# ScalarE's counts of the top-k search placed behind its copies of the transposed blocks

## What was changed

In each item ScalarE's counts for VectorE's stage at place 1 move from place 1 to place 2, behind the copy of the first half of the transposed block, and those for the stage at place 2 move to place 3, behind the copy of the second half. The order on the other engines, the instructions and their number stay the same.

```diff
@@ -1598,21 +1598,22 @@
                     act_sample(act, n - 2)
                 if n >= 4:
                     act_tile(act, n - 4)
-                act_stage(act, n, 1)
             if p == 2:
                 for use in MISC_AT.get(n, ()):
                     act_misc(act, use)
                 if n:
                     act_transposed(act, n - 1, 0)
-                act_stage(act, n, 2)
+                act_stage(act, n, 1)
                 if n == QIS_STEP:
                     act_idx_samples(act)
                 if n == MIX_STEP:
                     act_mix_a(act)
                 if n == B_FIRST:
                     act_sample_copies(act)
-            if p == 3 and n:
-                act_transposed(act, n - 1, 1)
+            if p == 3:
+                if n:
+                    act_transposed(act, n - 1, 1)
+                act_stage(act, n, 2)
             for m in range(KC):
                 if place == sq_place(m):
                     act.wait_ge(h_out_a, m + 1)
```

## The computation

```python
score = jnp.einsum('bqhs,bqh->bqs', jax.nn.relu(s), wi) * IDX_SCALE
score = jnp.where(causal[None], score, -jnp.inf)
_, sel = lax.top_k(score, n_sel)                       # 256 keys of each query
...
a = probs(q1, k1) - lam * probs(q2, k2)                # differential attention
o = jnp.einsum('bhqs,bshd->bqhd', a, v)
```

## Baseline

| | before |
|---|---|
| time, median of 3 runs | 1870.06 us (1867.92 to 1870.63) |
| time of the profiled execution | 1866.3 us |
| its span in the profile | 1864.6 us |
| TensorE busy | 1709.3 us (92%) |
| VectorE busy | 1070.0 us (57%) |
| ScalarE busy | 640.6 us (34%) |
| ScalarE's counts (L1259) | 93, of 1004 ns in the mean, 93.3 us |
| first and last count start | 499.3 us, 730.3 us |

### One profiled run, no edit

The page is one execution under the profiler, slowest core; times in us unless marked ns, Lnnn a source line. Parts: engine busy times, 40 slices in busy tenths (PEclk is TensorE's granted clock), DMA queues, the critical chain, the costliest instruction groups (busy, mean ns, idle before and its releaser), DMA issues.

```text
span 1864.6 us, 26374 instructions
## 1 busy us (share of the span) xinstructions
PE 1709.3 (92%) x9381; PEld 1404.3 (75%) x9381; DVE 1070.0 (57%) x2338; ACT 640.6 (34%) x1191; POOL 212.1 (11%) x356
## 2 busy tenths in 40 slices
PE   6989998997988897999999999799999999997893
PEld 5988897963445454666566569799999999997893
DVE  6456765285988888683333333545555555564544
ACT  5343443353465475232222222332222222225321
POOL 1000000122212212228223000000000000000000
PEclk9999999998989899899999999899999999999996
DMA  5331121331323223223222123021222122121012
GB/s 185 113 102 57 58 86 69 110 116 52 119 66 106 82 88 123 95 74 103 82 74 88 57 79 128 34 80 69 68 78 68 67 72 75 67 99 42 23 35 93
DMA packets 50220, 153.11 MB, mean 82 GB/s; under 512 B 9456, under 2 KB 12528, under 8 KB 50112
## 3 DMA queue, kind: packets, MB, share of 16 engines
q1 hardware_dynamic: 35248, 116.13, 18.1%
q0 software_dynamic: 14864, 35.60, 6.1%
HBM read 141.92 MB, written 9.76 MB: 81 GB/s over the span
## 4 chain that ended last, share of the span: by engine, by line
PE 59%; issue 12%; DVE 7%; ACT 2%; DMA 1%; POOL 1%; POOLq 1%; DVEq 0%; ACTq 0%
PE ps L1912 20%; PE ps L767 17%; PE ps L2013 9%; PE ps L1433 2%; PE ps L1447 2%; PE ps L1459 1%; PE ps L1405 1%; DVE junk_b L1203 1%; PE ps L1393 1%; PE ps L2179 1%; PE ps L1079 1%; DVE Pb_b L1639 1%; DVE SC L1111 1%; ACT act_junk L1259 1%; POOLq L1824 1%
## 5 line engine op out<-in xcount | busy, mean ns | idle before, releaser
L538 DVE TENSOR_TENSOR wl<-wr,wh 128x1024 fp32r<-128x1024 f32 x136 | 166.3, 1225 | 260.5 <-ACT wh L531 259.1
L531 ACT ACTIVATE wh<-wr 128x1024 fp32r<-128x1024 f32 x136 | 143.8, 1059 | 432.7 <-PE ps L1912 195.9
L767 PE MATMUL ps<-x_a,wr 128*128 128x384 f32 x704 | 275.6, 525 | 6.5 <-DVE x_a L1777 4.7
L1912 PE MATMUL ps<-xh_b,wh 128*128 128x336 f32 x832 | 265.1, 319 | 7.8 <-DVE xl_b L637 4.0
L1912 PE MATMUL ps<-xl_b,wh 128*128 128x336 f32 x832 | 265.7, 319 | 0.0
L1912 PE MATMUL ps<-xh_b,wl 128*128 128x336 f32 x832 | 264.1, 317 | 0.0
L767 PEld LDWEIGHTS ps<-x_a,wr 128*128 128x128 f32 x704 | 131.7, 203 | 85.9 <-issue 30.1
L1912 PEld LDWEIGHTS ps<-xh_b,wh 128*128 128x128 f32 x832 | 158.0, 190 | 9.5 <-DVE wl L538 4.4
L1912 PEld LDWEIGHTS ps<-xh_b,wl 128*128 128x128 f32 x832 | 158.1, 190 | 0.0
L1912 PEld LDWEIGHTS ps<-xl_b,wh 128*128 128x128 f32 x832 | 157.8, 190 | 0.0
L1510 ACT ACTIVATE Pb_b<-Pb_b,tiny 128x512 f32<-128x512 f32 (+5 forms) x72 | 69.9, 971 | 241.1 <-DVE tiny L1656 241.1
(11 more groups left out here) (365 smaller groups left out, 3202.9 us busy)
## 6 DMA issues: line engine op xcount, KB each, us to landing
wr<-in_weights SPq DMA_DIRECT2D x202, 512.0 KB, 3.3
pages<-in_d_pages POOLq DMA_DIRECT2D x128, 128.0 KB, 2.4
out_y<-TN SPq DMA_DIRECT2D x8, 528.0 KB, 2.7
pages<-in_c_pages POOLq DMA_DIRECT2D x128, 32.0 KB, 2.1
H<-in_xT SPq DMA_DIRECT2D x8, 336.0 KB, 9.2
H<-in_xT POOLq DMA_DIRECT2D x8, 336.0 KB, 5.7
H<-in_xT SPq DMA_DIRECT2D x8, 192.0 KB, 5.4
H<-in_xT POOLq DMA_DIRECT2D x8, 192.0 KB, 5.1
```

The costliest lines, as they stand in the source:

```text
L531: nc.scalar.activation(wh[:, slot], wr[:, slot], ACT.Copy).then_inc(w_hi, 1)
L538: nc.vector.tensor_tensor(wl[:, slot], wr[:, slot], wh[:, slot].bitcast(f32), ALU.subtract).then_inc(w_lo, 1)
L767: last = nc.tensor.matmul(out[:, cols], w, x, start=j == 0, stop=j == count - 1)
L1912: last = nc.tensor.matmul(bank(first_bank + c)[:, 0:CB], w, x, start=k == 0 and t == 0, stop=k == KC - 1 and t == 2)
```

## Forecast, written ahead of the run

In the second search TensorE and VectorE were taken as both mostly busy, handing work to each other, with VectorE setting the pace elsewhere. 17 us lost against 6 us credited gave about 10 us slower: 1880 us, range 1862 to 1893.

## Measured

Run time went up by 0.77%.

The changed kernel takes 1883.42 us (median of 4 runs, 1881.27 to 1883.88) against 1868.99 us before (4 runs): 1.0077 times as long, interval 1.0059 to 1.0094, so 14.4 us slower.

What follows compares the result with a forecast made beforehand.

Steps and rivals of the forecast that it cites:

- the first set's delay: In the second search, counts queued behind a copy go straight onto VectorE's path; an item's later counts have slack.
- The loss: VectorE's 13 waits for counts in the second search: each about 1.3 us longer, 17 us in all.
- the two items that were priced beforehand: Two second-search items where counts wait for transposes and a copy: 0.8 us later in one, 1.7 us in the other.
- the gain: TensorE gets first copies some 3 us earlier in the second search; about half its 12.4 us of waits, 6 us, credited.
- The strongest other outcome that was named: TensorE's copy waits bound most second-search items: 12.4 us off against some 5 us of copies, near 1862 us; faster 0.24.

## Looking back

### Why the kernel became slower, and why the prediction held

The main cause: VectorE begins each bit of the search by taking up ScalarE's counts of the bit before, and already waited for them in 13 of 31 bits; the change put the first of an item's two sets of counts behind TensorE's transposes and a copy, so this wait went from 14.8 to 32.5 us. VectorE sets the pace of the stretch from the first count to the last (as busy as before, its waits making up the rest), so the wait lengthened it by 13.6 us of the 15.0 us by which the profiled executions differ. Moving only the first set gave the whole loss (1.0078 times the time before, the full change 1.0077); moving only the second gave none (1.0005). And a mere ScalarE copy of 0.62 us put ahead of the first sets made VectorE wait 0.67 us longer in the item where it was read, and the kernel 1.0055 times as long.

That the first set's delay would go onto VectorE's path and the second's would not was forecast, and the traces bear it out set by set. Second sets start 0.03 us after their candidates with and without the change and are asked for 5.9 us after them or later; a set takes 3.3 us. The three counts run 1.14, 1.04 and 0.83 us. The Trainium skill, "ScalarE: Activation LUTs", section "Rules for kernel authors", budgets about 0.3 us for an activation and 0.83 ns an element: by that estimate 1.15, 1.04 and 0.83 us for 1024, 896 and 640 columns; the trace agrees, and shows 0.19 us to read out each accumulator beside it, of which about 0.1 us overlaps the count's end.

The loss was forecast as 1.3 us at each of 13 waits, 17 us; it was 17.7 us, but at 15 waits and unevenly, so the close sum is partly luck. Of the two items that were priced beforehand, one was to lose 0.8 us and lost 2.75 (its wait went from 1.14 to 3.89 us), the other was to lose 1.7 us and lost 2.12 (1.69 to 3.81 us). The forecast took the first one's transposes to end where they had ended before the change, but TensorE came to them late: it had stood idle for 3.85 us until a product of VectorE's was there, and then ran its dense matmuls at a lower clock. Against that, seven of the 16 first sets lost 0.5 us or less: there the transposes were done in time and only the copy was added. Where the shared bank had first to be emptied of another output, TensorE's transposes came later: five sets behind a decoding sequence's output lost 1.9 to 2.1 us each, three behind a finished tile's output 0.6 to 1.4 us. In four of the 16 the counts newly stand behind a gate activation of 0.5 us; in three of these it was over before the transposes were, and the fourth lost 0.2 us in all, so the loss is not made of this.

A copy of the same size ahead of the first set, with no transposes to wait for, added 7.7 us of waits and 9.6 us to the median; waiting for the transposes without the copy added 12.8 us of waits for counts and 11.3 us to the median. So both parts are real. In the profiled executions the wait for another engine is the larger; by the times, whose intervals overlap (1.0033 to 1.0077 and 1.0047 to 1.0099), that is not settled.

The term that was mis-sized is the gain. Half of the 12.4 us that TensorE waited for copies, 6 us, was credited to the time. TensorE did lose most of these waits (12.4 to 3.2 us), as forecast, but it then ran into waits for VectorE: those for gate products went from 0.8 to 11.6 us, those for a decoding sequence's probabilities from 2.0 to 5.2 us, and its idle time in the stretch rose from 33.3 to 39.8 us (length less busy time). In VectorE's account 4.2 us came off, its whole wait for the decoding sequences' logits. Even that is not shown to come from the earlier copies: VectorE reached each of these three waits of at most 1.48 us by 1.87 us later, since it had waited that much longer for counts, and at one of them the logits were no earlier than before. How much of the 4.2 us the earlier copies brought stays open.

So 10 us were forecast and 14.4 measured. Of the 4.4 us between them 1.8 us are the gain (4.2 us came off instead of 6), 0.7 us the loss (17.7 instead of 17), 1 us a rounding of the forecast (17 less 6 is 11), and 0.9 us lie outside VectorE's two waits. The strongest other outcome that was named, that TensorE's waits for copies bound most items and 12.4 us would come off, falls: these waits did go from 12.4 to 3.2 us, and the time rose all the same.

About 1.2 us of the difference between the two profiles lies before the first count (499.3 against 500.5 us); this part was not tested, and the kernels of the experiments begin the stretch anywhere from 495.9 to 504.0 us.

### What to carry to other kernels

When an instruction is moved behind another in one engine's queue, it inherits that one's waits and not only its duration: look at what the overtaking instruction waits for, at its worst items (here a copy of at most 0.6 us cost up to 2.75 us). Price the move on each receiving engine by the wait that it already has: an engine that already waits for the moved result loses the delay nearly one for one (0.67 us for a copy of 0.62 us), a result that is asked for microseconds after it is there costs nothing. And the credit for what is released earlier is bounded by what the pacing engine waited for it (here 4.2 us), not by the waits of the released engine (12.4 us). Nor is a wait that goes away always a gain from elsewhere: a delay of the pacing engine ahead of one of its own waits uses that wait up (1.87 us ahead of waits of 1.35 to 1.48 us).

### What the hardware showed beside this

In the stretch of the search the granted clock of TensorE fell with the change, from 0.90 to 0.86. With the first set alone moved it was 0.83, with the second set alone 0.90, with the extra copy 0.89. TensorE's busy time rose from 197.7 to 204.8 us, in part because the longer stretch holds more of its matmuls (853 against 836). What slowed most are the dense matmuls on VectorE's gate products, 516 ns in the mean before and 602 ns after (the lines give their count, busy us, mean ns and the idle time ahead of them; before, then after):

```profile
L767 PE MATMUL ps<-gu_a,wr 128*128 128x384 f32 x70 | 27.8, 516 | 0.8 <-issue 0.8
```

```profile
L767 PE MATMUL ps<-gu_a,wr 128*128 128x384 f32 x72 | 34.7, 602 | 11.6 <-issue 11.6
```

From 649.8 us on in the changed kernel TensorE stood idle for 3.85 us, until a gate product of VectorE's was there; two dense matmuls took 0.91 us before this gap and 1.62 us after it, and four 1.46 us before and 2.83 us after. The granted clock (third number from the right) shortly before the gap and from its end to the end of the transposes that follow:

```profile
646.00:649.80 3.80, 3.80 (x16) 1.59 (x14) 2.60 (x9) 3.09 (x8) 1.61 (x3) 1.00 0.72 244
653.67:660.90 7.23, 7.23 (x27) 4.98 (x27) 6.86 (x18) 1.95 (x4) 0.32 (x1) 0.55 0.10 32
```

So the matmuls behind the gap took nearly twice the time, at a clock close to the lower of its two levels (1.2 against 2.4 GHz). They stand directly ahead of transposes that ScalarE waited for, and the gap before them is a wait for VectorE; so VectorE's lateness, the clock and VectorE's wait for the counts can make each other worse. How much of the 17.7 us comes this way was not separated.
